# The order of w_in's casts and constants, scan masks from memset, and column blocks of the MLP moved into the passage, in a hybrid decoder layer

**Profiler page.** One profiled execution on the slowest core, in us unless ns is written; L12 is line 12 of the kernel. 1 busy time (PEld: TensorE's weight loads), 2 busy tenths in 40 slices (PEclk: granted clock), 3 DMA queues, 4 the chain that ended last, 5 costly groups with the idle time before them and its releaser, 6 DMA issues.

```text
span 941.1 us, 18127 instructions; the slowest of 8 cores (933.6 to 941.1 us)
## 1 busy us (share of the span) xinstructions
PE 880.6 (94%) x5986; PEld 522.3 (56%) x5986; DVE 425.8 (45%) x634; ACT 445.9 (47%) x819; POOL 293.3 (31%) x307
## 2 busy tenths in 40 slices
PE   2568999999999999799999999999999999999996
PEld 2226666666676666465446544654456445644762
DVE  3372666767666666521225322541166225621512
ACT  4355877777777764542126412551254124521421
POOL 0020556555644454233005310441045103610220
PEclk9778999999999999899999999999999999999999
DMA  8972299999995008658456984599459954884792
GB/s 249 335 252 83 33 145 122 144 127 132 144 115 107 7 1 265 229 179 288 170 215 224 295 312 175 187 307 350 140 184 301 335 192 171 287 300 163 233 334 98
DMA packets 36989, 186.56 MB, mean 198 GB/s; under 512 B 4514, under 2 KB 6818, under 8 KB 22436
## 3 DMA queue, kind: packets, MB, share of 16 engines
q1 hardware_dynamic: 32020, 166.54, 52.7%
q0 software_dynamic: 4880, 18.88, 16.7%
HBM read 186.45 MB, written 36.70 MB: 237 GB/s over the span
## 4 chain that ended last, share of the span: by engine, by line
PE 75%; DMA 8%; issue 5%; DVE 5%; ACT 5%; POOL 1%; SPq 1%; DVEq 0%; ACTq 0%; POOLq 0%
PE ps L1033 25%; PE ps L1013 24%; PE ps L713 8%; PE ps L905 5%; PE ps L723 5%; DMA wf<-w_in 4%; DMA xt<-x 3%; PE ps L978 1%; PE ps L880 1%; POOL Sr L604 1%; PE ps L924 1%; PE ps L719 1%; PE ps L949 1%; DVE rt L1171 1%; DVE rt L1170 1%
## 5 line engine op out<-in xcount | busy, mean ns | idle before, releaser
L1033 PE MATMUL ps<-wring,aT 128*128 128x512 bf16 x1088 | 240.1, 379 | 0.0
L1013 PE MATMUL ps<-h2T,wring 128*128 128x384 bf16 (+1 forms) x1488 | 233.7, 317 | 0.0
L684 POOL TENSOR_TENSOR aT<-rl 128x384 bf16<-128x384 f32 (+1 forms) x96 | 83.7, 873 | 367.5 <-ACT rl L1679 367.1
L1013 PEld LDWEIGHTS ps<-h2T,wring 128*128 128x128 bf16 x1488 | 144.3, 98 | 81.5
L1033 PEld LDWEIGHTS ps<-wring,aT 128*128 128x128 bf16 x1088 | 105.9, 98 | 125.3
L1679 ACT ACTIVATE rl<-ps 128x384 f32<-128x384 f32 (+1 forms) x192 | 89.6, 473 | 141.5 <-PE ps L1013 137.6
L723 PE MATMUL ps<-win,ogT 128*128 128x512 bf16 x544 | 136.7, 398 | 16.0 <-ACT win L1445 8.5
L713 PE MATMUL ps<-ogT,win 128*128 128x256 bf16 x1024 | 126.1, 279 | 13.8 <-ACT win L1445 6.1
L713 PEld LDWEIGHTS ps<-ogT,win 128*128 128x128 bf16 x1024 | 99.8, 100 | 33.1 <-issue 19.0
L1332 DVE TENSOR_TENSOR aT<-rl 128x384 bf16<-128x384 f32 (+1 forms) x96 | 61.7, 646 | 116.6 <-ACT rl L1679 115.7
L723 PEld LDWEIGHTS ps<-win,ogT 128*128 128x128 bf16 x544 | 51.5, 101 | 79.7 <-issue 29.2
(11 more groups left out here) (153 smaller groups left out, 1107.6 us busy)
## 6 DMA issues: line engine op xcount, KB each, us to landing
wring<-wu_s SPq DMA_DIRECT2D x48, 1024.0 KB, 5.2
wring<-wd_s SPq DMA_DIRECT2D x48, 1024.0 KB, 8.9
wf<-w_in SPq DMA_DIRECT2D x16, 1024.0 KB, 11.9
xt<-x SPq DMA_DIRECT2D x17, 512.0 KB, 18.8
Xb<-x SPq DMA_DIRECT2D x17, 512.0 KB, 10.1
y<-Xb SPq DMA_DIRECT2D x17, 512.0 KB, 9.2
wu_s<-w_up POOLq DMA_DIRECT2D x8, 1024.0 KB, 21.2
wd_s<-w_down POOLq DMA_DIRECT2D x8, 1024.0 KB, 40.3
```

What stands on the lines that cost most here:

```text
L684: g.tensor_tensor(out=aT[:, f, 0:n], in0=rl[m % 4][:, 0:n], in1=rl[m % 4][:, 0:n], op=ALU.mult).then_inc(g_aT, 1)
L1013: mm = pe.matmul(ps[bank][:, 0:n], lhsT=wup[w % NR][:, kc, (f % 4) * 128:(f % 4 + 1) * 128], rhs=h2T[:, kc, 0:n], start=kc == 0, stop=kc == 7)
L1033: mm = pe.matmul(ps[2 * l + half], lhsT=aT[:, 4 * q + f, l * 128:(l + 1) * 128], rhs=wdn[w % NR][:, f, half * 512:(half + 1) * 512], start ...
```

**Starting point.**

- time, median of 3 runs: 944.72 us (944.43 to 946.03)
- the profiled execution's time: 942.61 us
- its span, slowest core (core 3): 941.1 us
- spans of all cores: 933.6 to 941.1 us
- busy: TensorE, VectorE, ScalarE, GpSimd: 94%, 45%, 47%, 31%
- granted TensorE clock (share of full), 0 to 24, 24 to 40, 40 to 60, 60 to 80, 80 to 100, 100 to 120 us: 1.00, 0.89, 0.67, 0.74, 0.91, 1.00
- granted TensorE clock, 369 to 404 us: 0.90
- TensorE busy in 0 to 80 us, and in 369 to 404 us: 40.5 us, 28.4 us
- chain that ended last: TensorE 75%, DMA 8%, issue 5%, VectorE 5%, ScalarE 5%

**Reference program.**

```python
h = rmsnorm(x, norm_mix_w)
rq, rk, rv, rg, hq, hf, hi, hg = split(h @ w_in)       # 8 column blocks of 512
o_r = retention(rotary(rq), rotary(rk), rv)            # 4 heads, chunkwise, decay per head
o_h = hgrn2(silu(hq), f = lb + (1 - lb) * sigmoid(hf), k = 1 - f, v = hi)   # chunkwise
o = concat(head_rmsnorm(o_r) * silu(rg), head_rmsnorm(o_h) * silu(hg))
x = x + o @ w_out
x = x + square(relu(rmsnorm(x, norm_ffn_w) @ w_up)) @ w_down
y = rmsnorm(x, final_norm_w)                           # and the states after the last token
```

**Modification.** The scan masks (512 KB) are no longer loaded but set by GpSimd. `gtab` has a semaphore of its own; the other constants are loaded behind the last piece of w_in. Piece 9 is loaded ahead of tile 2, piece 12 ahead of tile 3. On VectorE casts 8 and 10 and the scan of tile 1 stand earlier among the other work, on ScalarE cast 7 stands behind the logarithms, casts 9 and 15 behind other work. In the steps the second scan of a pair stands behind the values. At the passage the transposes of the MLP's tiles 0 and 1 come before tile 16's work, into other banks, and the first column blocks stand between tile 16's instructions one by one.

```diff
 # SyncE
             for n in range(1, 6):
                 load_win(n)
-            load_consts(((gtab, gtab_d), (masks, masks_d), (scanm, scanm_d), (nwT, nwT_d), (epsr[0:2], epsr_d), (rowm, rowm_d)), d_cst)
             load_cs(0)
-            for n in range(6, 9):
+            for n in range(6, 10):
                 load_win(n)
             load_x_mixer(2)
-            for n in range(9, 12):
+            load_consts(((gtab, gtab_d),), d_gt)
+            for n in range(10, 13):
                 load_win(n)
             load_x_mixer(3)
-            for n in range(12, 16):
+            for n in range(13, 16):
                 load_win(n)
+            load_consts(((nwT, nwT_d), (masks, masks_d), (epsr[0:2], epsr_d), (rowm, rowm_d)), d_cst)
             load_cs(1)
 # GpSimd
+            g.memset(scanm, 1.0).then_inc(g_scanm, 1)
+            g.wait_ge(g_scanm, 1)
+            g.memset(scanm[:, 0, :].rearrange("p (n t) -> p n t", t=64)[:, :, 0:1], 0.0).then_inc(g_scanm, 1)
+            g.memset(scanm[:, 1, :].rearrange("p (n t) -> p n t", t=8)[:, :, 0:1], 0.0).then_inc(g_scanm, 1)
...
-            g.wait_ge(d_cst, 16 * NCST)
             rotated_q(0)
             rotated_q(1)
             rotated_k(0)
             rotated_k(1)
+            g.wait_ge(d_gt, 16)
+            g.wait_ge(d_cst, 16 * NCST)
 # TensorE
-            return 4 if b == 0 and l == 1 else 7
+            return (3, 5, 7)[l] if b == 0 else 7
...
             first_out_proj(2, 0)
+            h2_transposes(0, 0)
             sums_ret(15)
+            first_out_proj(2, 1)
             out_hg(15)
             update_hg(15, 1)
-            first_out_proj(2, 1)
+            h2_transposes(0, 1)
             sums_hg(15)
+            up_begin(0, 0, 256)
+
+            pe.wait_ge(a_h2T, 1)
             qk_transposes(16)
-            h2_transposes(0, 0)
+            up_begin(1, 0, 256)
             kt_transposes(16)
+            up_begin(2, 0, 256)
             scores_ret(16)
+            up_begin(3, 0, 256)
             scores_hg(16)
-            h2_transposes(0, 1)
-            up_begin()
+            h2_transposes(0, 2)
+            up_begin(4, 0, 256)
+            up_begin(5, 0, 256)
+            pe.wait_ge(v_Sh, 32)
+            for f in range(EARLY):
+                up_begin(f, 256, 384)
 # VectorE
             normed(0)
             cast_win(0)
             normed(1)
-            for n in range(1, 4):
-                cast_win(n)
+            cast_win(1)
+            cast_win(2)
             decay(0)
+            cast_win(3)
             decay(1)
             cast_win(4)
             cast_win(6)
-            v.wait_ge(d_cst, 16 * NCST)
+            v.wait_ge(g_scanm, 3)
             scan(0)
             rotary(0, 0)
+            scan(1)
+            cast_win(8)
             rotary(1, 0)
-            cast_win(8)
-            scan(1)
             kt_qt(0)
             rotary(0, 1)
+            kt_qt(1)
+            cast_win(10)
             rotary(1, 1)
-            cast_win(10)
             normed(2)
-            kt_qt(1)
+            v.wait_ge(d_gt, 16)
             values_ret(0)
+            cast_win(12)
             values_ret(1)
-            cast_win(12)
             normed(3)
             cast_win(14)
             normed(4)
+            v.wait_ge(d_cst, 16 * NCST)
...
                     rotary(s, 1)
-                    if s < 16:
-                        scan(s + 1)
...
                 values_ret(s)
+                if first_half and s < 16:
+                    scan(s + 1)
...
             normed_residual(0, 0)
+            residual(0, 1)
             state_hg(15, 0)
             gated_ret(15)
-            residual(0, 1)
+            normed_residual(0, 1)
             state_hg(15, 1)
+            residual(0, 2)
             gated_hg(15)
-            normed_residual(0, 1)
-            residual(0, 2)
 # ScalarE
             silu_q(1)
-            cast_win(7)
             a.preload_act_table_set("natural_log_exp_and_others")
             log_f(0)
             log_f(1)
+            cast_win(7)
+            exp_f(0)
             cast_win(9)
-            exp_f(0)
+            exp_f(1)
             square_x(2)
             cast_win(11)
-            exp_f(1)
             square_x(3)
...
             a.preload_act_table_set("silu_and_others")
+            silu_g(0)
             cast_win(15)
-            silu_g(0)
             silu_g(1)
...
             square_ret(15)
+            norm2(0, 1)
             cast_hg(15, 0)
-            norm2(0, 1)
+            copy_h2T(0, 0)
+            rstd_ret(15)
             square_hg(15)
-            rstd_ret(15)
+            copy_h2T(0, 1)
             rstd_hg(15)
-            copy_h2T(0, 0)
-            copy_h2T(0, 1)
             norm2(0, 2)
```

More of the change, by code:

```diff
@@ L100, in build_nc @@
     masks_d = din("masks", [128, 4, 128], BF16)
-    scanm_d = din("scanm", [128, 2, 512])
     rowm_d = din("rowm", [128, 16])
@@ L262, in build_nc @@
         g_init = sem("g_init")
+        g_scanm = sem("g_scanm")
+        d_gt = sem("d_gt")
         a_ss1 = sem("a_ss1")
@@ L359, in build_nc @@
         v_y = sem("v_y")
-        NCST = 6
+        NCST = 4
         FREE = {5: a_tanh, 4: a_silq, 3: a_gate, 7: a_gateh, 0: v_rotq, 1: v_rotk, 2: v_vp, 6: a_vph}
@@ L912, in h2_transposes @@
                 if b == 0 and l == 0:
+                    pe.wait_ge(v_qkT, 16)
+                elif b == 0 and l == 1:
+                    pe.wait_ge(v_ATh, 16)
+                elif b == 0:
                     pe.wait_ge(v_t1h, 16)
[L914 to L917, removed]
                 else:
@@ L960, in sample_sums, with up_begin @@
                 mm.then_inc(p_sss, 1)
[L962 to L983, removed]
+            def up_begin(f, c0, c1):
+                if c0 == 0 and f == 0:
+                    pe.wait_ge(d_w[0], 16)
+                    pe.wait_ge(v_x1, first[1])
+                    pe.wait_ge(a_h2T, 2)
+                elif c0 == 0 and f >= 3:
+                    pe.wait_ge((v_qkT, v_ktmh, v_ATh)[f - 3], NT)
+                elif c0 and f == 0:
+                    pe.wait_ge(a_h2T, 3)
+                if f == 4:
+                    pe.wait_ge(d_w[1], 16)
+                for kc in range(8):
+                    mm = pe.matmul(ps[up_bank(0, f)][:, c0:c1], lhsT=wup[f // 4][:, kc, (f % 4) * 128:(f % 4 + 1) * 128],
+                                   rhs=h2T[:, kc, c0:c1], start=kc == 0, stop=kc == 7)
+                if c0:
+                    mm.then_inc(p_up, 1)
             def up(b):
@@ L1770, in _consts @@
     masks[:, 3, :] = -masks[:, 2, :]
-    scanm = np.ones((128, 2, 512), dtype=f32)
-    scanm[:, 0, ::64] = 0.0
-    scanm[:, 1, ::8] = 0.0
     rowm = np.zeros((128, 16), dtype=f32)
@@ L1784, in _consts @@
         "masks": masks.astype(bf),
-        "scanm": scanm,
         "rowm": rowm,
```

**Forecast.** TensorE, 94% busy, was taken as the bound, so only its idle or below-2.4 GHz stretches could give time back. 944.7 less 7 (start) and 3.5 (passage) gave about 934 us, range 929.5 to 940.0.

**After the run.** Run time went up by 1.4%.

The changed kernel takes 957.89 us (median, 956.46 to 959.15) against 944.59 us: the ratio is 1.0140, 95% interval 1.0126 to 1.0154. It is slower by 1.4%, where 934 us was forecast.

What follows compares the result with a forecast made beforehand.

Steps and rivals of the forecast that it cites:

- the steps behind are TensorE's and shift whole: Steps between start and passage: they were to move earlier as a block with the start's 7 us, with no term of their own.
- The start: Up to the last cast of w_in: a full queue and earlier casts end it near 72 instead of 79.5; 7 us counted.
- tile 4: At the start: this tile of x lands at about 66 us, then square, table load, gate and cast end near 72.
- The passage: From steps to MLP: TensorE's idle time falls from 5.8 to about 4.4 us; 3.5 us entered in the sum.
- a clock that is kept: At the passage: with TensorE's clock kept 4 us are won, with part of it lost again about 3.
- The way to the other side: Start's stall only moves, tile 4 late behind constants; passage's longer ScalarE chain drops the clock further: 947 us; slower had 0.04.

**Why the prediction was wrong.**

The prediction said about 934 us (929.5 to 940), 10.5 us faster than before; measured were 957.9 us, 13.3 us slower (ratio 1.0140, interval 1.0126 to 1.0154).

**The main cause.** In the steps between start and passage the change moves one VectorE instruction, the second scan of each pair of tiles (a running sum over the tokens for the HGRN2 heads), behind three others: the state and the gated output of these heads and the values of the retention heads. It thereby ends so late that what stands behind it holds TensorE in every pair of steps: on ScalarE the exponentials of its result, a table load and the copy of the HGRN2 heads' values (vph), on VectorE a norm and the copy of the transposed q and k (qkT). With this move undone and all else of the change kept, the steps fell from 304.1 to 285.9 us and the kernel took 0.9931 of the time before, 938.2 to 941.0 us: so the rest of the change gains 0.7%, where 1.1% was forecast for the whole. With this move alone made in the kernel before, they rose from 283.3 to 304.0 us and the kernel took 1.0201 of it, 964 us.

**The step that failed.** The forecast summed a gain at the start and one at the passage and held that "the steps behind are TensorE's and shift whole". The last part failed: it took the steps to be free of the other engines. TensorE's waits in them were small before (4.3 us for the values of the retention heads, 0.8 us for vph), but the trace before shows how thin that was: qkT was copied to the end at 108.09 us for matmuls at 108.66, vph at 108.39 for matmuls at 108.88, 0.5 to 0.6 us of slack, and that only because TensorE had waited 0.62 us for the values just before. By the durations of the same trace the diff's move is worth more than that: three instructions of 0.66, 0.74 and 0.67 us stand ahead of the scan now. The move was in the diff; the sum has no term for it.

**What the move was worth in fact.** The values of the retention heads come earlier, which takes away seven waits of 0.6 us. For it the scan starts 1.85 us later (counted from TensorE's sums of squares of the HGRN2 heads), runs 0.73 us longer, begun behind GpSimd's decay of the state, and puts the table load and vph 2.36 us later. On the slowest cores TensorE's waits in the steps grew by 12.4 us. Its granted clock, 1.00 between 100 and 120 us before, was 0.91 there after, and the matmuls behind the waits for vph cost another 7.6 us. Together that is 20.0 of the 20.9 us that the steps lost on these cores.

**Which way it went.** Both followers of the scan were late, and they do not cost the same. With the copy vph moved ahead of the exponentials, and the scan left late, the wait for qkT stayed at 1.71 us a time, but the wait for vph and the half clock were gone: steps of 288.5 us, 0.9939 of the time before. About three quarters of the loss, 15.6 of 20.9 us, went through ScalarE. The Trainium skill, page ScalarE: Activation LUTs, section Table sets: the hidden batching unit, says that cheap functions such as copy are in every set; the trace agrees: moved ahead of the exponentials, the copy took 0.58 us under the set loaded for the logarithm, with no load ahead of it, and in the changed kernel 0.60 us under the set loaded for silu.

**The start** was right in mechanism: with casts earlier and the masks off it the queue stayed near 320 GB/s up to 67 us, where it had fallen as low as 93, and the last cast began at 71.4 instead of 77.0 us (about 69.5 was forecast, ending at 72). The slowest core of the profile won 5.2 us, the mean 4.1, where 7 were counted. The term that was mis-sized is tile 4: its load landed at 67.8, not at about 66 us, and the last cast still stands behind its square. With the start alone changed in the kernel before, the ratio was 0.9980 (0.9942 to 1.0019), not clear of 1.

**The passage** was right in direction: the idle time left was 4.2 us, down from 5.8 (4.4 forecast), with the wait for the third tile's norm the largest, 2.31 us. The slowest core gained 1.2 us and not 3.5, because the clock was not kept: eight matmuls behind the waits took 1.86 us where eight like them took 1.04 us later, and the last 64 took 6.24 us, where before the same and eight more took 5.46. On the three of eight cores whose granted clock stayed at 1.00 the passage took 29.8 us, 4.2 less than the 34.0 of the core that the forecast was read from, near the 4 us forecast for a clock that is kept. Alone on the kernel before, the passage's change took 0.9983 of the time (0.9968 to 0.9997).

**The way to the other side** that the forecast named, a stall that moves at the start and a passage whose clock drops further to 947 us, is not what happened: both parts won, and the loss lies in the steps between them.

**What to carry to other kernels.**

An engine at 94% with hardly a wait is not free of the others: look in the trace how long before its use each input was ready, and set every instruction that a diff moves against that slack. A producer's place in an in-order engine's list is judged by its longest chain of consumers on the other engines: here exponentials, a table load and a bank's release stood behind the scan, and the values put before it were only 0.6 us short. When a late producer cannot move, take what does not need it out from behind it: a copy of 0.6 us in another place gave most of the loss back.

**What the runs showed of the hardware.**

Waits of one or two microseconds could cost more than their length. Behind one wait of 1.70 to 1.81 us 16 matmuls took 1.91 us, as at the full clock, in all six pairs of steps in which it stood alone (the kernel with the copy vph moved). Behind 1.71 and 0.75 to 0.81 us, with four matmuls between, they took 3.56, 3.24 and 1.91 us, twice each, and behind a single wait of 2.44 us 3.56 us (the changed kernel). In the slow stretch looked at the granted clock was 0.53.

Where the scan and an instruction of GpSimd overlapped, the one that began second took longer than it did elsewhere. A scan of 128x512 in float32 took 1.22 us with GpSimd idle. It took 1.21 us where it began 0.28 us ahead of a GpSimd product, which then took 1.46 us and otherwise 0.73; it took 1.94 us where it began 0.20 us behind GpSimd's decay, which took 1.06 us there and 1.05 with VectorE idle. The Trainium skill, page Trainium Architecture — The Big Picture, section What this means for kernel authors, says that VectorE and GpSimd contend for a shared pair of ports as an exclusive lock; these times agree with that, and no run here shows the lock itself.
